# Feeding the router during the output projection, with the sixth modulation segment there and the expert path as the fall-through branch

## The diff under test

The phase "rt" is gone: its eight a units are woven into "wo" (`paapaapaapaapppp`). As each output chunk c of the projection is added to the residual, ScalarE writes its square to `sq2` and its prompt part times (1 + scale) * gain to `hT`, and GpSimd the sample part; the root mean square is not applied there. TensorE adds squares and logits in groups of four chunks between later units, the logits now with the router weights as the stationary operand. The shift `sh2` is turned into rows once (`shrow`) and multiplied with the router (`swr`, `rb3`). The per-token factor is applied when logits and rows leave PSUM: `rstd_c` on the logits and as ScalarE's scale on the rows, with the shift rows added by a matmul with `selroot` (the root itself), so that the factor cancels there. The two experts are picked on logits instead of probabilities; the gate values are computed after the index lists. The turns of `xT` into rows move between the first three experts. The weights of expert 0's gate and up are asked for in the middle of "wo", the other four blocks as the last ring slots come free. `If` tests `n_max < WIN + 1`, and the normal loop is its body; the path for crowded experts is `Else`. In the phase "co" a small load is issued after all units and not between them.

```diff
+WO_UNITS = "paapaapaapaapppp"
 
 PHASES = [("ada", 1, "a" * 16), ("glu", 1, WOVEN), ("z1", 1, "papapapa"), ("co", 1, CO_UNITS), ("xbc", 3, "pppp"), ("z2", 1, "pppp"), ("gs", 2, "pppp"), ("so", 1, SO_UNITS),
-          ("wo", 1, "pppppppp"), ("rt", 1, "aaaaaaaa")]
+          ("wo", 1, WO_UNITS)]
...
+            def first_expert(u):
+                if u == 8:
+                    sp.wait_ge(S["merged"], KC)
+                    expert_unit(0, 0, 0)
+                    expert_unit(0, 1, 0)
+
+            stream("wo", between=first_expert)
+            for e, part in ((0, 2), (1, 0), (1, 1), (1, 2)):
+                slot_used("wo", WO_UNITS, 0, len(WO_UNITS) - RING + SLOT_OF[e][part])
+                expert_unit(e, part, e)
...
+            gp.wait_ge(S["scale_ready"], 2)
+            for c in range(KC):
+                gp.wait_ge(S["x_mid"], c + 1)
+                gp.tensor_tensor(bl(hT[:, c:c + 1, NP:T]), bl(xT[:, c:c + 1, NP:T]), bc(scaleA[:, c:c + 1, 1:NSEQ], NL),
+                                 ALU.mult).then_inc(S["xs_s"], 1)
+                if c == 9:
+                    gp.wait_ge(S["rb_out"], 1)
+                    gp.tensor_tensor(rb3, rb3, rbias[:].unsqueeze(1).broadcast_to([P, 3, 36]), ALU.add).then_inc(
+                        S["rb_ready"], 1)
+            gp.wait_ge(S["root_ready"], 4)
+            gp.tensor_tensor(selroot, selx, stat[:], ALU.mult).then_inc(S["selroot_ready"], 1)
...
+            def scaled_chunk(c):
+
+                ac.wait_ge(S["x_mid"], c + 1)
+                if c >= 8:
+                    ac.wait_ge(S["sq_used"], c // 4 - 1)
+                ac.activation(sq2[:, c % 8], xT[:, c], ACT.Square).then_inc(S["sq_ready"], 1)
+                ac.activation(hT[:, c, 0:NP], xT[:, c, 0:NP], ACT.Identity, scale=scaleA[:, c, 0:1]).then_inc(S["xs_p"], 1)
+
+            def behind_units(u):
+
+                kind, n = WO_UNITS[u], WO_UNITS[:u].count("p")
+                if kind != "p" or n == 0:
+                    return
+                if n == 1:
+                    for par in range(2):
+                        ac.wait_ge(st_out[par], 128)
+                    ac.wait_ge(S["sf_out"], 16 * KC)
+                    ac.wait_ge(S["scale_ready"], 2)
+                scaled_chunk(2 * n - 2)
+                scaled_chunk(2 * n - 1)
+                if n == 2:
+                    ac.wait_ge(bank_ready[6], use("prep", 6))
+                    for q in range(4):
+                        ins = ac.activation(shrow[32 * q:32 * q + NSEQ], bank[6][32 * q:32 * q + NSEQ], ACT.Copy)
+                    ins.then_inc(bank_free[6], 1)
+                    ac.wait_ge(bank_ready[7], use("prep", 7))
+                    ac.activation(swr[0:NSEQ], bank[7][0:NSEQ, 0:36], ACT.Copy).then_inc(bank_free[7], 1)
+                if n == 3:
+                    ac.wait_ge(bank_ready[7], use("prep", 7, 1))
+                    act.mark(ac.activation(rb3.rearrange("p q n -> p (q n)"), bank[7][:, 0:108], ACT.Copy))
+                    act.wait(ac)
+                    ac.sem_inc(bank_free[7], 1)
+                    ac.sem_inc(S["rb_out"], 1)
+
+            walk("wo", part_mix, before=behind_units)
+            ac.activation(mean_t[:, 0:1], ones[:, 0:1], ACT.Sqrt)
+            scaled_chunk(KC - 2)
+            scaled_chunk(KC - 1)
+            ac.wait_ge(bank_ready[7], use("logits", 7))
+            ac.activation(lsb[:], bank[7][:, 0:T], ACT.Copy).then_inc(bank_free[7], 1)
+            ac.wait_ge(bank_ready[4], use("root", 4))
+            ac.activation(root_c, bank[4][:, 0:3], ACT.Sqrt, scale=1.0 / (32 * D), bias=eps_t).then_inc(S["root_ready"], 1)
+            ac.wait_ge(bank_ready[6], use("root", 6))
+            ac.activation(stat[:], bank[6][:, 0:T], ACT.Sqrt, scale=1.0 / (32 * D), bias=eps_t).then_inc(S["root_ready"], 1)
+            ac.sem_inc(bank_free[4], 1)
+            ac.sem_inc(bank_free[6], 1)
+
+            def rows_out(q, j, src):
+
+                rows = src.shape[0]
+                at = 32 * j if q == 2 else 0
+                dst = stage[q][0:rows].rearrange("p (k c i) -> p c i k", k=KC, c=KC)[:, 4 * j:4 * j + 4]
+                return ac.activation(dst, src.rearrange("p (c i k) -> p c i k", c=4, i=EG), ACT.Identity,
+                                     scale=rstd_c[at:at + rows, q:q + 1])
+
+            def rows_of(q, parts):
+                for j in parts:
+                    b = TURN_BANK[j]
+                    ac.wait_ge(bank_ready[b], use("turns", b, q))
+                    rows_out(q, j, bank[b][:]).then_inc(bank_free[b], 1)
+
+            ac.wait_ge(S["rstd_ready"], 1)
+            rows_of(0, range(4))
+            ac.wait_ge(bank_ready[4], use("strip", 4))
+            for j in range(4):
+                ins = rows_out(2, j, bank[4][32 * j:32 * j + 32])
+            ins.then_inc(bank_free[4], 1)
+            rows_of(1, range(4))
...
+            with ac.If(n_max < WIN + 1):
...
+            def sums(q):
+
+                if q == 0:
+                    fill("sums", 6)
+                pe.wait_ge(S["sq_ready"], 4 * q + 4)
+                for c in range(4 * q, 4 * q + 4):
+                    g = c % 4
+                    mm = nc.tensor.matmul(bank[6][32 * g:32 * g + 32, 0:T], ones[:, 0:32], sq2[:, c % 8], start=(c < 4),
+                                          stop=(c >= KC - 4))
+                if q < 3:
+                    mm.then_inc(S["sq_used"], 1)
+                else:
+                    mm.then_inc(bank_ready[6], 1)
+
+            def logits(chunks):
+
+                for c in chunks:
+                    if c == 0:
+                        pe.wait_ge(S["wr_loaded"], 32)
+                        fill("logits", 7)
+                    pe.wait_ge(S["xs_p"], c + 1)
+                    pe.wait_ge(S["xs_s"], c + 1)
+                    g = c % 2
+                    mm = nc.tensor.matmul(bank[7][64 * g:64 * g + 64, 0:T], wr[:, c], hT[:, c], start=(c < 2), stop=(c >= KC - 2))
+                if c == KC - 1:
+                    mm.then_inc(bank_ready[7], 1)
+
+            def between_units(u):
+
+                kind, n = WO_UNITS[u], WO_UNITS[:u].count("p")
+                if kind != "p":
+                    return
+                if n == 1:
+                    pe.wait_ge(S["wr_loaded"], 32)
+                    fill("prep", 6)
+                    for j in range(4):
+                        for q in range(4):
+                            mm = nc.tensor.matmul(bank[6][32 * q:32 * q + NSEQ, P * j:P * j + P], mod[:, 3 * KC + 4 * q + j], ident[:],
+                                                  start=True, stop=True)
+                    mm.then_inc(bank_ready[6], 1)
+                    fill("prep", 7)
+                    for c in range(KC):
+                        mm = nc.tensor.matmul(bank[7][0:NSEQ, 0:36], mod[:, 3 * KC + c], wr[:, c, 0:36], start=(c == 0),
+                                              stop=(c == KC - 1))
+                    mm.then_inc(bank_ready[7], 1)
+                if n == 2:
+                    pe.wait_ge(S["pooled"], 1)
+                    fill("prep", 7, 1)
+                    for q, (t0, rows) in enumerate(TOK):
+                        if q < 2:
+                            nc.tensor.matmul(bank[7][:, 36 * q:36 * q + 36], selx[0:NSEQ, t0:t0 + P], swr[0:NSEQ], start=True, stop=True)
+                        else:
+                            for r in range(4):
+                                mm = nc.tensor.matmul(bank[7][32 * r:32 * r + 32, 72:108], selx[0:NSEQ, NP:T], swr[0:NSEQ], start=True,
+                                                      stop=True)
+                    mm.then_inc(bank_ready[7], 1)
+                if n in (3, 5, 7):
+                    q = n // 2 - 1
+                    sums(q)
+                    logits(range(4 * q, 4 * q + 4))
+
+            project("wo", gb, before=between_units)
...
+            def rows_in(q, j):
+
+                b = TURN_BANK[j]
+                fill("turns", b, q)
+                for c in range(4 * j, 4 * j + 4):
+                    nc.tensor.matmul(bank[b][:, P * (c % 4):P * (c % 4) + P], hT[:, c, P * q:P * q + P], ident[:],
+                                     start=(c % 4 == 0), stop=False, skip_group_check=True)
+
+            def shift_rows(q, parts):
+
+                pe.wait_ge(S["selroot_ready"], 1)
+                for j in parts:
+                    b, k = TURN_BANK[j], slice(32 * j, 32 * j + NSEQ)
+                    nc.tensor.matmul(bank[b][:], selroot[k, P * q:P * q + P], shrow[k], start=False, stop=True,
+                                     skip_group_check=True).then_inc(bank_ready[b], 1)
+
+            def strip_rows():
+
+                fill("strip", 4)
+                for c in range(4):
+                    for j in range(4):
+                        nc.tensor.matmul(bank[4][32 * j:32 * j + 32, P * c:P * c + P], hT[:, 4 * j + c, NP:T], ident[:],
+                                         start=(c == 0), stop=False, skip_group_check=True)
```

(196 more changed lines are left out.)

350 lines of the change are left out of this document (176 added, 174 removed).

## The program it belongs to

```python
mod = jax.nn.silu(c) @ w_ada + b_ada                    # 2048 x 12288 weights
sh1, sc1, g1, sh2, sc2, g2 = jnp.split(mod[:, None, :], 6, axis=-1)
...                                                     # SSD and Conformer branches
mixed = (jax.nn.sigmoid(gate_ssd) * ssd_branch + jax.nn.sigmoid(gate_conf) * conf_branch) @ w_o
x = x + g1 * mixed
h2 = _rmsnorm(x, norm_ffn_g) * (1 + sc2) + sh2
x = x + g2 * _hier_moe(h2, ...)
# _hier_moe, cut:
g_prob = jax.nn.softmax((hf @ w_gr + b_gr).astype(f32), axis=-1)      # 4 groups
g_top, g_idx = lax.top_k(g_prob, 1)
e_logit = (hf @ w_er + b_er).astype(f32).reshape(-1, N_GROUPS, EXPERTS_PER_GROUP)
e_logit = jnp.take_along_axis(e_logit, g_idx[:, :, None], axis=1)[:, 0]
e_top, e_idx = lax.top_k(jax.nn.softmax(e_logit, axis=-1), TOP_K_IN_GROUP)
e_top = e_top / jnp.sum(e_top, axis=-1, keepdims=True)
...                                                     # gate = g_top * e_top at the two chosen of 32 experts
hidden = jax.nn.silu(jnp.einsum('td,edf->tef', hf, w_gate)) * jnp.einsum('td,edf->tef', hf, w_up)
out = jnp.einsum('tef,efd->td', hidden * gate[:, :, None], w_down)    # 32 experts, 2048 x 256 x 3 weights each
```

## Where the time went without the edit

| | before |
|---|---|
| median of 3 runs | 2166.08 us (2165.28 to 2169.87) |
| profiled execution | 2164.45 us, span 2162.6 us |
| TensorE busy | 1920.3 us (89%) |
| VectorE / ScalarE / GpSimd busy | 676.3 / 253.9 / 260.6 us |
| DMA moved | 509.11 MB, mean 235 GB/s |
| chain that ended last | PE 73%, DMA 20% |

### One profiled run, no edit

How to read it: one execution, slowest core, us unless ns; L and a number is a source line. 1 busy time by engine, 2 the same in 40 slices (tenths; PEclk the granted TensorE clock), 3 DMA queues, 4 the chain that set the end, 5 groups by cost and what they waited for, 6 DMA issues and landing times.

```text
span 2162.6 us, 31905 instructions
## 1 busy us (share of the span) xinstructions
PE 1920.3 (89%) x12573; PEld 1414.9 (65%) x12573; DVE 676.3 (31%) x1525; ACT 253.9 (12%) x584; POOL 260.6 (12%) x424
## 2 busy tenths in 40 slices
PE   7599999999969999999999999999878787778773
PEld 3177777776647777777767757777656665655651
DVE  3145664655210033323555531110311111111114
ACT  1010000001220000011222210000320000000002
POOL 1003150505000000001111200000101111111100
PEclk9799999999979999999999999999889999999996
DMA  9965555455664434326553476634679999999994
GB/s 383 384 228 194 177 166 185 157 175 184 239 200 144 129 117 148 124 78 201 152 150 122 132 263 214 200 118 155 272 294 369 419 411 402 398 403 399 394 377 159
DMA packets 242820, 509.11 MB, mean 235 GB/s; under 512 B 18327, under 2 KB 208979, under 8 KB 212467
## 3 DMA queue, kind: packets, MB, share of 16 engines
q1 hardware_dynamic: 232813, 496.06, 62.7%
q0 software_dynamic: 9904, 11.66, 1.6%
HBM read 500.01 MB, written 33.48 MB: 247 GB/s over the span
## 4 chain that ended last, share of the span: by engine, by line
PE 73%; DMA 20%; DVE 2%; ACT 2%; issue 1%; SPq 1%; DVEq 0%; POOLq 0%; ACTq 0%
PE bank L1174 44%; DMA ring<-in_w_exp_up 10%; PE bank L1409 6%; PE bank L1182 6%; DMA ring<-in_w_exp_gate 5%; PE bank L1623 5%; DMA ring<-in_w_ada 4%; PE bank L1647 3%; PE bank L1193 2%; PE bank L1395 1%; PE bank L1608 1%; PE bank L1424 1%; PE bank L1441 1%; PE bank L1480 1%; PE bank L1402 1%
## 5 line engine op out<-in xcount | busy, mean ns | idle before, releaser
L1174 PE MATMUL bank<-hT,ring 128*128 128x288 f32 x2304 | 566.5, 409 | 3.1 <-DVE hT L1749 3.1
L1174 PEld LDWEIGHTS bank<-hT,ring 128*128 128x128 f32 x2304 | 440.1, 192 | 131.7 <-issue 11.0
L1174 PE MATMUL bank<-work,ring 128*128 128x288 f32 x1536 | 377.6, 409 | 21.5 <-DMA ring<-in_w_conf_out 20.3
L1174 PEld LDWEIGHTS bank<-work,ring 128*128 128x128 f32 x1536 | 293.1, 191 | 108.0 <-DMA ring<-in_w_conf_out 21.2
L1623 PE MATMUL bank<-work 128*64 128x128 f32 x2048 | 133.7, 295 | 50.6 <-issue 35.3
L1623 PE MATMUL bank<-ring,work 128*64 128x128 f32 x2048 | 127.6, 288 | 51.6 <-DMA ring<-in_w_exp_gate 35.3
L1623 PEld LDWEIGHTS bank<-work 128*64 128x64 f32 x2048 | 127.2, 151 | 66.7 <-issue 47.8
L1623 PEld LDWEIGHTS bank<-ring,work 128*64 128x64 f32 x2048 | 121.3, 146 | 67.4 <-issue 50.1
L1810 DVE SCALAR_TENSOR_TENSOR rs<-work,vcol,rs 128x256 f32<-128x256 f32 x232 | 133.3, 575 | 0.0
L1409 PE MATMUL bank<-hT,ring 128*128 128x288 f32 x512 | 128.4, 409 | 0.0
L1810 DVE SCALAR_TENSOR_TENSOR stat<-work,vcol,stat 128x256 f32<-128x256 f32 x232 | 128.0, 552 | 0.0
(11 more groups left out here) (359 smaller groups left out, 1319.4 us busy)
## 6 DMA issues: line engine op xcount, KB each, us to landing
ring<-in_w_in SPq DMA_DIRECT2D x52, 2048.0 KB, 8.2
ring<-in_w_ada SPq DMA_DIRECT2D x48, 2048.0 KB, 12.4
ring<-in_w_exp_down SPq DMA_DIRECT2D x32, 2048.0 KB, 13.9
work<-in_w_exp_gate SPq DMA_DIRECT2D x16, 2048.0 KB, 17.6
work<-in_w_exp_up SPq DMA_DIRECT2D x16, 2048.0 KB, 22.8
ring<-in_w_exp_gate SPq DMA_DIRECT2D x16, 2048.0 KB, 18.3
ring<-in_w_exp_up SPq DMA_DIRECT2D x16, 2048.0 KB, 23.1
ring<-in_w_conf_out SPq DMA_DIRECT2D x8, 2048.0 KB, 9.2
```

The source lines that it names most:

```text
L1174: mm = nc.tensor.matmul(bank[b][:, 0:T], ring[:, s, kk, j * P:(j + 1) * P], rhs[:, kk], start=(kk == 0), stop=(kk == KC - 1))
```

## Expected

TensorE bounds the output projection, mostly TensorE work plus dependencies the stretch to expert 0, transfers the expert stage. Added 31 plus left 38 make 69 us against 83.5: gain 14, less 1, giving 2153 us, range 2144 to 2162.

## Measured

The edit saved 1.3% of the run time.

The changed kernel takes 2138.18 us (median of 4 runs, 2134.97 to 2141.5) against 2167.36 us for the kernel before (4 runs beside them): ratio 0.9865, 95% interval 0.9843 to 0.9886, which is 25 to 34 us less. The prediction was 2153 us, range 2144 to 2162: the direction was right, the forecast gain of 13 us was about half of the 29 us measured.

What follows compares the result with a forecast made beforehand.

Steps and rivals of the forecast that it cites:

- Removed behind the projection: Between the output projection's end and expert 0: 38 us left of 83.5, with the gather at 4 us instead of 10.99.
- Added inside the projection: Output projection, where TensorE is full: segment 15, sum and logit matmuls about 12, preparing matmuls about 4, 31 us together.
- The jump: Branch to the expert path: 7.06 us of "issue" leave expert 0's start; 1 us lost at the end, row turns included.
- The expert stage: From the first experts on: transfers at 0.99 to 1.01 of their time fix its length; the end moves with its start.
- The strongest way to the other side: Output projection: late segment blocks and ScalarE's held queue make it grow 50 us instead of 31, 2172 us; slower 0.06.

## Looking back

### Why the size was wrong, point by point

**The main causes of the 29 us.** There are two, of about the same size. One is a small request that no longer stands in front of weight blocks in the Conformer output projection: put back alone in the changed kernel, the time is 2150.83 us instead of 2138.18, and moved alone in the kernel before, 2151.92 us instead of 2168.33. The other is the stretch from the start of the output projection to the first expert, 207.9 us before and 189.2 after in the profiled executions: the projection grew by 26.4 us and what stands between its end and expert 0 shrank by 45.2. The chains name the pieces that went: the sum of squares and the logits (20.3 us before, 1.7 after), the normalising passes between them (14.9 us), 6.7 us of the gather, and 7.06 us of "issue" ahead of expert 0's first turn, in which TensorE waited for nothing that the profile shows. No run puts one of these back alone, so their shares are read from the chains and not shown by a run. A run does show that the sixth segment's place inside the projection is needed for the gain: as one block behind it, the kernel took 2166.79 us. Against both gains, the expert stage and the end became 9.3 us longer.

**The order of requests, left out of the sum.** The prediction looked only at the projection and what follows. The diff also moved a load of the convolution state behind the blocks of an earlier phase, and the page already had the price: TensorE idle 20.3 us for `ring<-in_w_conf_out`, the longest single wait of TensorE in the whole trace. SyncE had stood 23.2 us at that load, which waits for VectorE's `dtA`, with blocks of independent weights behind it. This is the step that failed: the moved request was counted as nothing, and it measured 12.7 to 16.4 us. With that request put back, the changed kernel took 2150.83 us, 2 us below the forecast and inside its range. That the rest comes so close is in part luck, as two misses pull against each other: the stretch to the first expert gained 18.8 us where 14 were forecast, and what follows lost 9.3 us where 1 was.

**Removed behind the projection, right in its sum and not in its path.** The prediction left 38 us between the projection's end and expert 0; the trace shows 38.3 (83.5 before). The gather, 10.99 us before and 4 us by estimate, took 4.33. But the last 10 us before the first turn of expert 0's rows were to be sort, lists, ids and the gather. In the trace the index lists are written at 1555.88 us, and the gather starts 6 us later, at 1561.95, because the token rows have to be turned, evicted and stored first; their store alone is 4.74 us of the chain, and the sum has no term for it. The agreement also hangs on the clock: the same stretch took 35.0 and 35.15 us in two variants whose clock stayed up in the row turns.

**Added inside the projection, mis-sized.** The prediction had 31 us, of which 12 for three quarters of the sums and logits, both at the price that a matmul of the sum had in the kernel before. The projection grew by 26.4 us. A quarter of both costs 0.62 + 1.12 us, so three quarters cost 5.2 us: the 32 records of the whole sum of squares take 2.7 us where 32 records took 7.9 before, while the mean duration of one is nearly the same (415 ns against 406), so they overlap more. Each fills 32 output partitions, one of four strips of a bank, where it filled all 128. The Trainium skill, "TensorEngine Tiling (Array Packing)", section "When to Use Tiling", has four-fold column tiling for a stationary side 32 wide and two-fold for 64; the trace agrees in kind, with a factor of 2.9 for the sum. The rest of the growth is the segment, 14.7 us as predicted, its turn 0.4, the preparing matmuls about 2.8, and 4.3 us of waits (2.4 for a projection block, 0.7 for a segment block, 1.2 for ScalarE). Together that is 27.4 us, 1 more than the growth, as the busy times of neighbouring groups overlap at their ends.

**The jump, wrong on both sides.** A jump to the path that runs stood at the entry of the branch; with the paths exchanged it stands at the exit, over the path that was skipped. The prediction booked the 7.06 us of "issue" ahead of the first turn as a gain and 1 us, together with the row turns, as the loss at the other end. In the kernel before, ScalarE evicted the sixth segment until 1593.95 us, when the gather had just landed (1594.05), and TensorE's next matmul came at 1601.12, so the jump stood in the open:

```profile
1591.31 2.64 ACT L812 ACTIVATE mod<-bank,vcol 128x9 f32<-128x9 f32 x16 [0.75 <-PE bank L1153]
...
1601.12 1.12 PE L1608 MATMUL bank<-ident,work 128*128 128x128 f32 x4 [9.84 <-issue]
```

In the changed kernel TensorE has been idle for the gather since 1560.7 us. With the paths exchanged again, and so the jump back at the entry, the stretch to expert 0 was 35.15 us, against 38.3 us at a lower clock and 35.0 us at the same clock in two traces with the jump at the exit. The jump is now at the exit, where nothing hides it: TensorE stood 4.80 us in the changed kernel and 3.56 and 3.38 us in two variants of it. The end behind the last down projection took 50.2, 47.8 and 46.5 us in those three, against 44.7, 45.0 and 44.2 us in the three traces whose normal path is the `Else`. With the paths exchanged again the changed kernel took 2131.79 us, 6.4 us less. The Trainium skill, "Runtime: NRT & Kernel Launch", section "Instruction fetch mechanics", says that a taken branch to a page outside the sequencer's window forces a fetch before execution goes on; the trace agrees with a stall at the exit, and shows 3.4 to 4.8 us there. One of the two queues that the profile calls "instruction" (q8) moved one or two packets, 0.02 to 0.03 MB, in each of these three stops, and none in the 8 to 10 us behind the last down projection in the three traces without a stop there.

**The expert stage, nearly right.** The prediction said that its length is fixed by the transfers and the end moves with its start. From expert 0 to the last expert's up weights it took 501.4 and 501.1 us in the two traces with the row turns of the residual ahead of the experts, and 504.6 to 505.2 us in the four with them between the first three experts. That is 3.2 to 4.1 us more, where 1 us was booked for this and the jump. The length is not fixed by the transfers from the first expert on: over experts 0 to 3 of the changed kernel they were at 0.75 of their time and TensorE was busy 54.2 of 58.4 us. The chain shows the turns there (from 1579.78 to 1582.91 us behind the first expert's up weights), but no run moved them alone, so this cause is argued and not shown.

**The strongest way to the other side.** The prediction's main risk was that the segment's blocks come late and ScalarE holds its queue, so that the projection grows by 50 us. That did not come: it grew by 26.4 us, and TensorE waited 0.7 us in it for the segment's blocks and 1.2 us for ScalarE.

**Open.** The exchange of the branch is worth 6.4 us by the medians, while the end behind the last down projection accounts for 2 to 6 us by the traces. Whether the rest is the spread between executions was not tried; one of the four runs with the paths exchanged (2136.62 us) is as slow as those of the changed kernel (2134.97 to 2141.5 us). That the stop at the exit is an instruction fetch was not tested by a run of its own either. Traces of kernels with the same code up to the projection already differ by up to 7.5 us in where it starts (1376.4, 1379.9 and 1383.9 us in three of them), so a profiled span alone settles nothing of that size.

### What to carry to other kernels

Read every hunk of a diff against the wait table of the whole trace, also the one that looks like tidying: the largest single wait of TensorE had one cause, one request in program order ahead of independent weight blocks. Weaving a phase that needs many transfers and little of TensorE into one that is bound by TensorE pays through the transfers (0.39 of their time used there before, 0.68 after). So price it by the time that the same blocks take in the other place, and not by the 14.7 us of TensorE: as one block behind the projection the segment took 34.5 us. And before booking a jump or a wait as a gain, ask what the engine would wait for in its place in the new order, and where the jump goes instead.

### What was not expected of the hardware

A short stall was followed by slower work. Behind the 4.80 us stop at the exit the granted clock of TensorE was at the lower of its two levels (0.50, 1.2 GHz) until the end of its row work; with the jump elsewhere it was 1.00 in the first 4 us and 0.66 after. From the end of the last down projection to the end of the row work it took 18.3, 16.0 and 14.7 us in the three traces with a stop of 4.80, 3.56 and 3.38 us, and 8.4, 8.7 and 10.1 us in the three without. The clock also falls in those three, only later (down to a mean of 0.56 to 0.66 over the next 13 us), so the stop is not the only thing that lowers it. The windows of the changed kernel (the stall, the row work):

```profile
2086.90:2091.70 4.80, 0.02 (x1) 0.00 (x0) 0.75 (x1) 0.00 (x0) 0.97 (x1) 0.76 0.32 72
2091.70:2105.30 13.60, 12.61 (x32) 4.77 (x32) 0.00 (x0) 4.73 (x8) 0.00 (x0) 0.50 0.69 260
```

and of the variant with the paths exchanged:

```profile
2089.00:2093.00 4.00, 3.26 (x24) 1.65 (x20) 0.75 (x1) 2.44 (x5) 0.96 (x1) 1.00 0.58 162
2093.00:2106.00 13.00, 6.06 (x18) 2.06 (x18) 2.13 (x4) 3.71 (x8) 0.01 (x1) 0.66 0.67 239
```

The lower clock also accounts for the difference between 38.3 us to expert 0 in the changed kernel's trace and 35.15 us in that variant's. The last 16 matmuls of the row turns took 3.71 us at 0.50 in one and 1.98 us at 1.00 in the other, the shift rows behind them 2.02 against 1.06, and the last step of the ranks 1.43 against 0.90: 3.2 us in all. Here the work ahead of the fall was the same: TensorE stood 0.57 us in the 3 us from 1537 in the one trace and from 1542 in the other, and was busy all of the next 8 us and more in both. Why the clock fell in one and not in the other stays open.
